# Finer first transfers, and an earlier place for the HGRN levels, state and output in one layer of a hybrid decoder

## The edit

The first x and weight transfers are halved, one k tile each, and rounded and subtracted by halves; the parameters come on ScalarE's queue. Eight products of constants (`WARM`) precede the first. The mean squares go from slot 2 to 3. A group's first product into a PSUM bank waits for the read of that bank, not of all four. The levels stand one in a slot, from gate slot 9 to gate slot 15; transposed keys go from K to slots 16 and 17, state and output products to slot 18, the output's norm to 19 and its turning to 20 (`S_OC`); the six buffers that open with it are then first used four units earlier.

```diff
-S_MEAN = 2
+S_MEAN = 3
...
-S_LEVEL = [S_I + 1, S_I + 2, S_I + 2, S_I + 3, S_I + 3, S_SQ, S_SQ]
-S_KD = [S_K, S_K, S_K + 1, S_K + 1]
+S_LEVEL = [S_GATE[0], S_I, S_I + 1, S_I + 2, S_I + 3, S_SQ, S_GATE[1]]
+S_KD = [S_G, S_G, S_G + 1, S_G + 1]
...
-S_KV = S_K + 2
-S_ON = S_V
-S_YC = S_V + 1
+S_KV = S_GATE[3]
+S_ON = S_KV + 1
+S_OC = S_KV + 2
+S_YC = S_V
...
+WARM = 8
...
-             zip((SLOTS[S_YC][2], SLOTS[S_V + 4][2], U_BR[1], U_OUT), JOINS, (*JOINS[1:], N_PLACES))}
+             zip((SLOTS[S_OC][2], SLOTS[S_V + 4][2], U_BR[1], U_OUT), JOINS, (*JOINS[1:], N_PLACES))}
...
-            sp.dma_start(par[:], par_in_).then_inc(par_in, 16)
-            for q in range(4):
+            for k in range(2):
+                sp.dma_start(xin[:, k], xt[:, k]).then_inc(x_in[0] if k else x_first, 16)
+                sp.dma_start(raw_tile(0)[:, 512 * k:512 * k + 512], wu[0][:, 512 * k:512 * k + 512]).then_inc(
+                    raw_there(0)[0] if k else first_half, 16)
+            for q in range(1, 4):
                 sp.dma_start(xin[:, 2 * q:2 * q + 2], xt[:, 2 * q:2 * q + 2]).then_inc(x_in[q], 16)
                 load_unit(q)
+            for U in range(4, RAW):
+                load_unit(U)
             sp.dma_start(rgw, rgw_in_).then_inc(rgw_in, 16)
...
-            tables(SQRT_SET)
+            act.dma_start(par[:], par_in_).then_inc(par_in, 16)
+            tables(EXP_LN_SET)
             act.wait_ge(par_in, 16)
-            for q in range(KT // 2):
+
+            for k in range(2):
+                act.wait_ge(x_in[0] if k else x_first, 16)
+                mark(a_.activation(hhi[:, k], xin[:, k], ACT.Identity, scale=gain0[:, k:k + 1]), h_hi)
+                act.wait_ge(*(raw_there(0) if k else (first_half, 16)))
+                c = slice(512 * k, 512 * k + 512)
+                mark(a_.activation(whi[:, 0, c], raw_tile(0)[:, c], ACT.Copy), hi_act if k else hi_first)
...
-                if k % 2 == 0:
-                    split_lo(todo.pop(0))
+                if k < 2:
+                    c = slice(512 * k, 512 * k + 512)
+                    dve.wait_ge(*((hi_act, 1) if k else (hi_first, 1)))
+                    mark(v.tensor_tensor(wlo[:, 0, c], raw_tile(0)[:, c], whi[:, 0, c].bitcast(F32), ALU.subtract),
+                         lo_dve if k else lo_first)
...
-                if u == 0 and group:
-
-                    pe.wait_ge(full_read, 4 * group)
...
+                        if k == 0 and group:
+
+                            pe.wait_ge(full_read, 4 * (group - 1) + j + 1)
...
+            pe.wait_ge(const_ready, 1)
+            for _ in range(WARM):
+                mm(pside[:, 0:P], ones[:], ident[:], start=True, stop=True)
...
-                    if s - 1 in OWN_INDEX:
+                    if s - 1 in OWN_INDEX and s - 1 != S_HQ:
                         combine_own(OWN_INDEX[s - 1])
...
-                    if s == S_YC:
+                    if s == S_OC:
                         transposes_o()
...
+                if s - 1 == S_HQ:
+                    combine_own(OWN_INDEX[S_HQ])
```

More of the change, by code:

```diff
@@ L286, in trunk @@
         out_sent = sem("out_sent")
+        x_first, first_half, hi_first, lo_first = sem("x_first"), sem("first_half"), sem("hi_first"), sem("lo_first")
         const_ready = sem("const_ready")
@@ L368, in _ @@
             sp.dma_start(gains[:], gains_in).then_inc(gains_got, 16)
-            for U in range(4, NU):
+            for U in range(RAW, NU):
                 load_unit(U)
@@ L501, in split_hi @@
                 mark(a_.activation(whi[:, F % RING], raw_tile(FULL_UNITS[F]), ACT.Copy), hi_act)
-            tables(SQRT_SET)
+            act.dma_start(par[:], par_in_).then_inc(par_in, 16)
+            tables(EXP_LN_SET)
             act.wait_ge(par_in, 16)
-            for q in range(KT // 2):
+            for k in range(2):
[4 more added lines that the diff above has]
+                mark(a_.activation(whi[:, 0, c], raw_tile(0)[:, c], ACT.Copy), hi_act if k else hi_first)
+            for k in range(2):
+                mark(a_.activation(xsq[:, k], xin[:, k], ACT.Square), sq_done)
+            for q in range(1, KT // 2):
                 act.wait_ge(x_in[q], 16)
@@ L513, in _, with root_mean_squares @@
                     mark(a_.activation(xsq[:, k], xin[:, k], ACT.Square), sq_done)
[L515 to L518, removed]
+            def root_mean_squares():
+                tables(SQRT_SET)
+                act.wait_ge(const_ready, 1)
+                act.wait_ge(ms_done, 1)
+                mark(a_.activation(rstd_row, pside[:], ACT.Sqrt, scale=1.0 / D, bias=epsb[:]), rs_ready)
+                mark(a_.activation(rstd_tok[:], pown[:, 1, 0:5], ACT.Sqrt, scale=1.0 / D, bias=epsb[:]), rs_ready)
             def read_full(s):
@@ L550, in copy_kd, with output_norm @@
                         mark(a_.activation(kdt[:, h], pside[:], ACT.Copy), kdt_copied)
+            def output_norm():
+                act.wait_ge(o_done, 1)
+                mark(a_.activation(o_sb[0:OWN, :], pside[0:OWN, :], ACT.Copy), o_read)
+                after()
+                for h in range(4):
+                    scratch = lev_q[h // 2][0:OWN, P * (h % 2):P * (h % 2) + P]
+                    step(a_.activation(scratch, o_sb[0:OWN, h * P:(h + 1) * P], ACT.Square,
+                                       accum_out=hg_ss[0:OWN, h:h + 1]))
+                after()
+                tables(SQRT_SET)
+                mark(a_.activation(hg_ss[0:OWN], hg_ss[0:OWN], ACT.Sqrt, bias=epsb[0:OWN], scale=1.0 / P), on_a)
             def softplus(part):
@@ L578, in recurrence_gate @@
                 mark(a_.activation(rg_a[:, j], pown[:, 1], ACT.Sigmoid, bias=c_ba[:, j:j + 1]), rg_sig)
-                copy_kd(S_GATES[j], 0)
             def root(i):
@@ L602, in _ @@
                     forget_softplus(0)
+                if s == S_ON:
+                    output_norm()
+                copy_kd(s, 0)
                 if s in S_GATES:
@@ L610, in _ @@
                     split_hi(F)
+                copy_kd(s, 1)
+                if s == S_MEAN:
+                    root_mean_squares()
                 if s == 2:
-                    tables(EXP_LN_SET)
                     step(a_.activation(ca, c_lam, ACT.Abs))
@@ L668, in _ @@
                     mark(a_.activation(f_t[:, :, 0:PREV], f_t[:, :, 0:PREV], ACT.Exp), d_exp)
[L670 to L681, removed]
                 if s in S_GATES:
@@ L687, in _ @@
                     mark(a_.activation(rg_u[:, j], pown[:, 1], ACT.Sigmoid, bias=c_bx[:, j:j + 1]), rg_sig)
-                    copy_kd(s, 1)
                     if j == 3:
@@ L787, in _ @@
             dve.wait_ge(par_in, 16)
-            todo = list(range(RING))
             def add_square(k):
@@ L799, in _ @@
                                             ALU.mult, ALU.subtract), h_lo)
-                if k % 2 == 0:
-                    split_lo(todo.pop(0))
+                if k < 2:
[3 more added lines that the diff above has]
+                         lo_dve if k else lo_first)
+                elif k % 2 == 0:
+                    split_lo(k // 2)
                 elif k >= 3:
@@ L812, in _ @@
                                  ALU.mult), own_ready)
-            dve.wait_ge(rs_ready, 2)
-            mark(v.reciprocal(rstd_tok[:], rstd_tok[:]), rstd_ready)
-            mark(v.reciprocal(rstd_row, rstd_row), rstd_ready)
             step(v.memset(rg_xp[:, :, 0:3], 0.0))
@@ L884, in _ @@
             for s in range(S_TAIL):
-                if s == S_F + 3:
-                    read_full(s)
                 if s and SLOTS[s - 1][:2] == ("full", W_SK) and SLOTS[s - 1][4] == 3:
@@ L913, in _ @@
                     split_lo(F)
+                if s == S_MEAN:
+                    dve.wait_ge(rs_ready, 2)
+                    mark(v.reciprocal(rstd_tok[:], rstd_tok[:]), rstd_ready)
+                    mark(v.reciprocal(rstd_row, rstd_row), rstd_ready)
+                    read_full(S_F + 3)
                 if s == 4:
@@ L1070, in full_unit @@
                 group = FULL_SLOT.index(FIRST_SLOT["full", what])
-                wait_unit(U)
-                if u == 0 and group:
-                    pe.wait_ge(full_read, 4 * group)
+                if U:
+                    wait_unit(U)
                 for kk in range(2):
                     k = 2 * u + kk
+                    if U == 0:
+                        pe.wait_ge(*(lo_count(0) if kk else (lo_first, 1)))
                     if group == 0:
```

## What the kernel has to compute

```python
h = rms_norm(x, ln_gains[l, 0])
proj = h @ w_in[l]                      # 1024 -> 8 * 512 + 3 * 1024
(rg_x, sb_q, sb_k, sb_v, hg_q, hg_f, hg_i, hg_g, gate_a, gate_b, gate_c) = jnp.split(proj, split_points, axis=-1)
y_a = rg_lru(causal_depthwise_conv(rg_x, conv_w[l], conv_b[l]), ...)
y_b = stick_breaking_attention(sb_q.reshape(hs), sb_k.reshape(hs), sb_v.reshape(hs))
y_c = hgrn2_branch(hg_q, hg_f, hg_i, hg_g, lower_bounds[l], hgrn_norm[l])
merged = (sigmoid(gate_a) * (y_a @ w_branch[l, 0]) + sigmoid(gate_b) * (y_b @ w_branch[l, 1])
          + sigmoid(gate_c) * (y_c @ w_branch[l, 2]))
x = x + rms_norm(merged @ w_out[l], ln_gains[l, 1])
h2 = rms_norm(x, ln_gains[l, 2])
x = x + rms_norm(square(relu(h2 @ w_up[l])) @ w_down[l], ln_gains[l, 3])

# hgrn2, per chunk:
attn = einsum('bhtk,bhtsk,bhsk->bhts', qc, decay, kc)
o = einsum('bhts,bhsv->bhtv', attn, vc) + einsum('bhtk,bhkv->bhtv', qc * exp(b), state)
new_state = exp(b_last) * state + einsum('bhsk,bhsv->bhkv', kc * exp(b_last - b), vc)
```

## Baseline

| | |
|---|---|
| median of three runs | 322.36 us (322.04 to 323.76) |
| profiled execution | 321.05 us, its span 318.5 us |
| TensorE (PE) busy | 274.3 us, 86% of the span |
| VectorE, ScalarE, GpSimd busy | 109.1, 115.9, 53.3 us |
| DMA, 16 engines | 77.61 MB, mean 244 GB/s |
| DMA share, 142 to 172 us and 262 to 302 us | 0.00 to 0.01, and 1.00 to 1.01 |
| PE's longest waits | 10.5 us for the first lo (L783); 5.5 us of L1198 for L1012; 2.1 us of L1084 for the reads L830 |
| PE's granted clock, 172 to 182 us | 0.66 (24 products begun; 45 in the next 10 us) |

### Profiler output for the unedited kernel

The page is one execution under the profiler, slowest core; times in us unless marked ns, Lnnn a source line. Parts: engine busy times, 40 slices in busy tenths (PEclk is TensorE's granted clock), DMA queues, the critical chain, the costliest instruction groups (busy, mean ns, idle before and its releaser), DMA issues.

```text
span 318.5 us, 3802 instructions; the slowest of 8 cores (314.7 to 318.6 us)
## 1 busy us (share of the span) xinstructions
PE 274.3 (86%) x1244; PEld 158.5 (50%) x1244; DVE 109.1 (34%) x149; ACT 115.9 (36%) x171; POOL 53.3 (17%) x65
## 2 busy tenths in 40 slices
PE   0399999999998989999793999998769999996763
PEld 0386758858774336786572776336223333331110
DVE  0596798458666812100405800331231000000002
ACT  2781679940117226440599005942011111100001
POOL 2147521115114106132030000220000000000000
PEclk9999999999999999999998799999796999998998
DMA  6999989029406999940000979999999999999981
GB/s 147 322 352 333 334 237 302 25 90 266 173 0 164 308 338 339 337 169 0 0 2 0 337 256 250 333 324 346 335 356 286 319 344 353 331 335 302 340 323 42
DMA packets 21763, 77.61 MB, mean 244 GB/s; under 512 B 2672, under 2 KB 2928, under 8 KB 21744
## 3 DMA queue, kind: packets, MB, share of 16 engines
q1 hardware_dynamic: 21744, 77.37, 75.1%
HBM read 77.10 MB, written 0.26 MB: 243 GB/s over the span
## 4 chain that ended last, share of the span: by engine, by line
PE 59%; DMA 12%; ACT 10%; SPq 8%; issue 5%; DVE 5%; DVEq 0%; ACTq 0%
PE pown L1107 19%; PE pacc L1084 9%; PE pacc L1086 9%; PE pacc L1085 9%; SPq L359 7%; DMA raw<-in_wu 6%; DMA arena<-in_wu 6%; PE pown L1142 2%; ACT whi L501 2%; PE pown L1097 1%; PE pside L1232 1%; PE pacc L1208 1%; PE pacc L1219 1%; PE pside L1179 1%; PE pside L1160 1%
## 5 line engine op out<-in xcount | busy, mean ns | idle before, releaser
L1084 PE MATMUL pacc<-hhi,whi 128*128 128x512 f32 x96 | 39.5, 412 | 14.3 <-DVE wlo L783 14.3
L1086 PE MATMUL pacc<-hhi,wlo 128*128 128x512 f32 x96 | 38.0, 395 | 0.0
L1085 PE MATMUL pacc<-hlo,whi 128*128 128x512 f32 x96 | 37.9, 395 | 0.0
L1084 PE MATMUL pacc<-whi,hhi 128*128 128x512 f32 x64 | 26.7, 418 | 2.1 <-DVE arena L830 2.1
L1084 PEld LDWEIGHTS pacc<-hhi,whi 128*128 128x128 f32 x96 | 18.4, 192 | 19.8 <-issue 16.3
L390 POOL TENSOR_TENSOR wlo<-raw,whi 128x1024 fp32r<-128x1024 f32 x8 | 19.5, 2435 | 47.2 <-ACT whi L501 47.2
L783 DVE TENSOR_TENSOR wlo<-raw,whi 128x1024 fp32r<-128x1024 f32 x10 | 14.8, 1478 | 33.3 <-ACT whi L501 33.3
L1086 PE MATMUL pacc<-whi,hlo 128*128 128x512 f32 x64 | 25.9, 405 | 0.0
L1085 PE MATMUL pacc<-wlo,hhi 128*128 128x512 f32 x64 | 25.9, 405 | 0.0
L1051 DVE TENSOR_TENSOR arena<-pacc,gains 128x512 f32<-128x512 f32 x1 | 0.7, 692 | 67.4 <-ACT arena L759 67.4
L501 ACT ACTIVATE whi<-raw 128x1024 fp32r<-128x1024 f32 x18 | 18.9, 1053 | 11.5 <-DMA raw<-in_wu 9.2
(11 more groups left out here) (213 smaller groups left out, 393.0 us busy)
## 6 DMA issues: line engine op xcount, KB each, us to landing
raw<-in_wu SPq DMA_DIRECT2D x76, 512.0 KB, 14.1
arena<-in_wu SPq DMA_DIRECT2D x35, 512.0 KB, 18.2
late<-in_wu SPq DMA_DIRECT2D x28, 512.0 KB, 17.6
arena<-in_xt SPq DMA_DIRECT2D x4, 512.0 KB, 10.2
gains<-in_gains SPq DMA_DIRECT2D x1, 768.0 KB, 14.7
arena<-in_rgw SPq DMA_DIRECT2D x1, 512.0 KB, 12.6
gates<-in_wu SPq DMA_DIRECT2D x1, 512.0 KB, 19.0
x_tok<-in_xo SPq DMA_DIRECT2D x1, 256.0 KB, 12.0
```

The costliest lines, as they stand in the source:

```text
L1084: mm(pacc[:, j], left[0], right[0], start=(k == 0), stop=False)
L1085: mm(pacc[:, j], left[0], right[1], start=False, stop=False)
L1086: last = mm(pacc[:, j], left[1], right[0], start=False, stop=(k == KT - 1))
```

## Timing with the edit

The edit saved 1.2% of the run time.

The changed kernel took 318.76 us (median of four runs, 317.00 to 320.48) against 322.51 us before (four runs): ratio 0.9877, 95% interval 0.985 to 0.9905. It is faster by 3.75 us, where 8.5 was forecast. On a second chip the same two kernels gave 0.9802 (0.971 to 0.9893). Some executions on the second chip fell into a slower state at a lower clock, and every ratio here is one of fast runs. In the profiled execution on the first chip cores 6 and 7 ran parts of the change at a lower granted clock (0.81 from 24 to 36 us, 0.92 and 0.86 in the stretches from there to 66 us), while the other six had 1.00; in the one on the second chip all eight had 1.00 there.

What follows compares the result with a forecast made beforehand. TensorE's pace was taken to bound the kernel until V is done, then the 16 DMA engines, over 95% busy in nearly every stretch. Terms -6 - 10.5 + 8 = -8.5 us gave 314 us, range 306.5 to 319.5.

Steps and rivals of the forecast that it cites:

- 6 us from the start: First stage: half-size transfers and warm-up products start products near 7.5 us; with later mean squares it ends about 6 us earlier.
- 10.5 us from the waits in V: In V: 5.5 us output wait, 2.1 us four-bank wait and about 3 us half clock after the transposes go.
- 8 us lost to the moved levels: From gate slot 9: stalls, half clock and key transposes, less some time given back, net loss about 8 us.
- 5.8 for the wait: Level 0 behind gate slot 9: TensorE stalls 5.8 us until own-token keys are ready at 77.1 us.
- 2 for level 1: One slot after level 0: level 1 queues behind the decay subtraction ending at 82.6 us, about 2 us more.
- 3 for half clock: After the stall at level 0: TensorE at half clock costs perhaps 3 us.
- 1 for the keys: Key transposes waiting for the last merge cost 1 us.
- less 2 to 3: Slots following the first levels: fewer levels inside them give back 2 to 3 us.
- this bound: At the start: the second weight unit still lands near 12.6 us, which holds part of the gain.
- The step from V's end to the end: Tail after V: DMA-bound, last weight lands 121 us after V's end, so the end moves as V's end does.

## Review

### Why the prediction was wrong, and what in it held

The forecast was 8.5 us less; the measured change was 3.75 us less (322.51 to 318.76 us, ratio 0.9877), and about 2% less on a second chip (0.9802). The time lies inside the range given, 306.5 to 319.5 us, but the forecast gain is more than twice the measured one. The forecast was the sum of three terms: 6 us from the start, 10.5 us from the waits in V, and 8 us lost to the moved levels.

**The main cause of the gain** is the earlier place of the HGRN's transposed keys, state, output, norm and turning, ahead of K and no longer in K and V. TensorE before stood 5.5 us in V for the turned output. The rows of the kernel before (core 4) say why:

```profile
164.00 0.30 ACT L681 ACTIVATE hg_ss<-hg_ss,epsb 64x4 f32<-64x4 f32 x1
168.32 1.91 ACT L703 ACTIVATE arena<-arena 128x2048 f32<-128x2048 f32 x1
170.34 2.29 DVE L990 SCALAR_TENSOR_TENSOR arena<-arena 128x2048 f32<-128x2048 f32 x1 [10.23 <-ACT arena L703]
173.30 0.68 DVE L1012 TENSOR_TENSOR arena<-arena,hg_rstd 64x512 f32<-64x512 f32 x1
174.13 0.66 PE L1198 MATMUL pside<-ident,arena 64*128 64x64 f32 x4 [5.47 <-DVE arena L1012]
```

ScalarE had the root of the output's norm at 164.3 us, but VectorE's program has an RG-LRU product (L990) ahead of the normalising one (L1012), and L990 waited for ScalarE's exponentials and square of the RG-LRU until 170.3 us. After the wait TensorE ran at half clock, 0.43 us a product in place of 0.23, until 180.2 us; at the start of V it had also waited 2.1 us for four banks. With this part alone (and the one-bank wait and the later mean squares) the kernel took 312.29 us, ratio 0.9592: 13 us less. In that run the stretch from own SQ to V's end took 84.4 us, the median of the eight cores, against 94.3 us before on the first chip; another 1.6 us lies ahead of gate slot 9, where only the smaller moves stand. In the changed kernel K and V together are 19.1 us shorter on core 0, against 8.8 us more between own SQ and K. The net is 10.3 us on core 0 and 9.8 us in the median of the eight cores, close to the 10.5 us that was predicted. What the one-bank wait is worth by itself was not measured.

**The main cause of the loss** is the level table. Level 0 went behind gate slot 9, which ends 3.6 us after RG, while its operands need a read, a scan and a copy that end 9.4 us after RG. TensorE waited 6.2 us (5.8 predicted) and ran at half clock behind it. On core 0 it took 10.8 us from gate 9 to I in place of 3.6, and from gate 9 to the end of I 7.8 us more in all, where 8 was predicted. With the level table alone put back the kernel took 310.86 us, ratio 0.9589 against 0.9802, so it costs about 7 us of time. That the total agrees is in part luck. The parts of the predicted loss (5.8 for the wait, 2 for level 1, 3 for half clock and 1 for the keys, less 2 to 3) add up to 8.8 to 9.8 us and not to 8. TensorE did not wait for level 1 at all; it waited 1.7 us for the last level's keys, which the prediction did not have.

**The step that failed: the start, put at 6 us.** Halved first transfers, products of constants ahead of the first, and later mean squares were to end the first stage (F) 6 us earlier. It ended 2.4 to 4.7 us earlier on the eight cores, from 39.0 to 36.2 us in the median (2.8 us), and 3.4 us earlier on core 0. In time the start is worth about 2 us (320.07 us with the old start put back into the change, 318.0 us with the whole change on the same chip), and nothing that shows once the levels stand as before (0.9589 with the new start, 0.9592 with the old one). Two things limited it. The first is the second weight unit, whose transfer was not made earlier. Its remainder was ready at 15.96 us on core 6, and its products began there at 16.2 us, 2.7 us earlier than the 18.9 us of core 4 before. A faster first unit gains no more: on core 3 the first unit began its last product at 13.43 us, and TensorE waited 2.1 us for the second, until 15.89 us. The prediction named this bound, but its 6 us go beyond it. The second is that the gain thins out later. With the levels as before, the new start led the old one by 3.5 us at F's end, 1.6 us at V's end and 0.8 us at the end of the span (medians of the eight cores). It was halved where ScalarE's last copy of turned keys stands behind the rounding of a K unit: on the slowest core of each run that unit's transfer began 3.2 us earlier with the new start and landed 1.6 us earlier. The products of constants gained nothing: without them the ratio was 0.9798, with them 0.9802.

**The second step that failed: one core's rows stood for all eight.** The forecast was worked out from the rows of core 4, the slowest before. On that core, and on core 0, V ended 6.5 us earlier and the span 7.7 us, near the forecast. But these two gained most. Over the eight cores V's end moved by 0.7 to 6.5 us, 5.3 us in the median, and the median end moved by 3.8 us. Part of the difference is the granted clock of cores 6 and 7 on the first chip, 0.81 to 0.92 in stretches from 24 to 66 us: RG ended at 65.6 and 65.4 us there, against 63.0 us in the median of the other six. In the four executions the slowest of the other six cores ended 1.5, 6.2, 2.8 and 0 us before the slowest of all, so an estimate of what cores 6 and 7 cost the time is about 2 us, the median of these four. What sets their clock no run shows. It is not the whole difference: on the second chip, with all cores at 1.00 in that stretch, the slowest core of the change still ended at 316.5 us.

**The step from V's end to the end held, to 1 or 2 us.** The last weight landed 122.5 us after V's end on core 6, the slowest after, and 121 us on core 4, the slowest before. With the six buffers opened four units later, as before the change, the ratio was 0.9807 against 0.9802, so the loads that they bring forward show no gain. With the levels put back, V ended 8.0 us earlier than with the change on the same chip and the span 6.7 us earlier (medians of the eight cores), so the tail gave back little more than 1 us.

### What to carry to other kernels

When a side computation is moved to an earlier slot, find the last engine that makes its operands, and count from what that engine itself waits for: an engine that works in program order makes the operand no earlier because its consumer has moved. Split a bundle of such moves before it is kept; here one line cost about half of what the rest gained (7 of 13 us). A start that is made earlier is worth only as much as the transfers behind the first allow, and a later wait for a transfer can take part of that again. Read the stages on every core, not on the one that gains most.

### What the runs showed of the hardware

A small VectorE subtraction took nine times as long beside a GpSimd product. The timeline of both engines, after, core 6:

```profile
104.41 0.43 DVE L922 TENSOR_TENSOR lev_q<-own_b 128x256 f32<-128x256 f32 x1
...
108.81 3.85 DVE L922 TENSOR_TENSOR lev_q<-own_b 128x256 f32<-128x256 f32 x1
...
108.40 3.98 POOL L469 TENSOR_TENSOR arena<-arena 128x1792 f32<-128x1792 f32 x1 [1.26 <-ACT arena L705]
```

The same instruction, on one shape, took 0.43 us alone and 3.85 us when it began inside GpSimd's 3.98 us; it ended at 112.66 us, 0.28 us after GpSimd at 112.38. All eight cores show it, with 3.85 to 3.89 us. This made level 6 late, and TensorE waited 1.7 us for its keys:

```profile
PE pside L1189 <- POOL lev_k L450: 1.7, 1, 1.7
```

The Trainium skill, on the page "SBUF — State Buffer", section "SBUF: two separate sides", states that a VectorE instruction with two SBUF inputs and a GpSimd instruction that reads SBUF share a port pair as an exclusive lock, which the one that starts first holds for the whole instruction. The trace agrees: VectorE's 3.85 us are the rest of GpSimd's instruction (3.57 us) and 0.28 us more.

Behind the 6.2 us wait TensorE ran at half clock, and for a different time on each core: 0.43 us a product until 76.3 us on core 0, where it had begun again at 72.5 us, and until 81.7 us on core 6, where it had begun again at 75.4 us. On core 6, from 72 to 82 us, with 3.4 us of the wait in it, TensorE began 22 products at a granted clock of 0.52, and 55 (some of them short) in the next 10 us at 1.00. With the levels put back the clock stayed at 1.00 from 61 to 81 us on core 0.
